# Early write-back of nine weight pieces, two lent weight slots, and LayerNorm sums on Pool in an eight-core encoder trunk

### What is the reference?

```python
# layer 0
z = rmsnorm(h, g0) @ even_w_in                        # 1024 -> 1536
ya = mixer_a(gelu(u), gelu(v), ...)                   # gating over 128 positions
yb = mixer_b(zb, w_pool, scale)                       # trailing means
h = h + concat(ya, yb) @ even_w_out
h = h + swiglu(rmsnorm(h), wg0, wu0, wd0)             # 1024 -> 2816 -> 1024
# layer 1
z = rmsnorm(h, g1) @ odd_w_in                         # 1024 -> 2560
c = causal_depthwise_conv(a * sigmoid(g), w_dw) + b_dw    # 31 taps, 512 channels
yc = silu(layernorm(c, ln_g, ln_b))                   # over the 512 channels
yd = bg * causal_depthwise_conv(cg * xin, d_w_dw)     # 3 taps
h = h + concat(yc, yd) @ odd_w_out
h = h + swiglu(rmsnorm(h), wg1, wu1, wd1)
out = rmsnorm(h, final_g)
```

### Which lines change?

`_keep_use` returns 0 instead of 1 or 2 for nine pieces: two of the three of `in0`, both of `out0`, the last three of `in1`, and two of the second half of the first down projection. They are written back at their first use. Two lent slots (unused tile buffers: half of `hb[2]`, and `acc`) join the five for the pieces at positions 7 to 43 and 7 to 21 of the order; `plan` gives each piece the slot that was used longest ago. In `ln_copies` Pool adds the four groups, and their squares, in f32 before one bf16 rounding, and one matmul with ones replaces four, twice. For the first tile the convolution gets four taps instead of five at each step of the up projection; the rest of the taps, the sums and `ln_rest` come later, within the two halves of the down projection.

```diff
+EXTRA = {5: (7, 43), 6: (7, 21)}
@@ def _keep_use(u):
     if u[1] in ("in0", "out0"):
-        return 1
+        return int(u == ("kn", "in0", None, 512, 512))
+    if u[1] == "in1" and u[3] >= 1024:
+        return 0
     if u[1] in ("in1", "out1"):
         return 1 + UNIT_AT[u] % 2
     if u[0] == "down" and u[1] == 0:
-        return int(u[3] > 0)
+        return int(u[2] == 0 and u[3] > 0)
@@ def _build(tpc, order, seen):
+    wring.append(hb[2][:, 2:4, :].rearrange("p b d -> p (b d)").bitcast(BF16))
+    wring.append(acc[:].rearrange("p c t -> p (c t)").bitcast(BF16))
+    def wkeys(s):
+        more = {5: [("h", 2, b, k) for b in (2, 3) for k in (0, 1)], 6: [("acc", c) for c in range(4)]}
+        return [("w", s, 0), ("w", s, 1)] + more.get(s, [])
+    slots, before = [], []
+    def plan(n):
+        last = {s: -1 for s in range(NSLOT)}
+        for pos in range(n):
+            for s, (a, b) in EXTRA.items():
+                if pos == a:
+                    last[s] = -1
+                if pos == b + 1:
+                    del last[s]
+            s = min(last, key=lambda k: last[k])
+            slots.append(s)
+            before.append(last[s])
+            last[s] = pos
@@ issue_load, use
-        s = pos % NSLOT
+        s = slots[pos]
@@ def lookahead():
-        while not hold and issued[0] < released[0] + NSLOT:
+        while not hold and issued[0] < len(units) and before[issued[0]] < released[0]:
@@ def ln_copies():
+        def add(out, a, b, reads, writes):
+            P.pool(lambda e: e.tensor_tensor(out=out, in0=a, in1=b, op=ALU.add), reads=reads, writes=writes)
+        f = [Fp[i][:, 0:T] for i in range(6)]
         for c in range(4):
-            P.act(lambda e, c=c: e.activation(out=hB[:, c, :], in_=acc[:, c, :], func=AF.Copy),
-                  reads=[("acc", c)], writes=B_KEYS)
-            P.act(lambda e, c=c: e.activation(out=hB[:, 4 + c, :], in_=acc[:, c, :], func=AF.Square),
-                  reads=[("acc", c)], writes=B_KEYS)
+            P.act(lambda e, c=c: e.activation(out=f[c], in_=acc[:, c, :], func=AF.Square),
+                  reads=[("acc", c)], writes=[kF(c)])
+        for c in (0, 2):
+            add(f[4 + c // 2], acc[:, c, :], acc[:, c + 1, :], [("acc", c), ("acc", c + 1)], [kF(4 + c // 2)])
+            add(f[c], f[c], f[c + 1], [kF(c), kF(c + 1)], [kF(c)])
+        add(hB[:, 0, :], f[4], f[5], [kF(4), kF(5)], B_KEYS)
+        add(hB[:, 1, :], f[0], f[2], [kF(0), kF(2)], B_KEYS)
 
     def ln_rest():
-        b1 = next_bank()
-        for c in range(4):
-            mm(psb[b1][:], ones[:], hB[:, c, :], c == 0, c == 3, ["ones"] + B_KEYS, b1)
-        b2 = next_bank()
-        for c in range(4):
-            mm(psb[b2][:], ones[:], hB[:, 4 + c, :], c == 0, c == 3, ["ones"] + B_KEYS, b2)
+        b1, b2 = next_bank(), next_bank()
+        mm(psb[b1][:], ones[:], hB[:, 0, :], True, True, ["ones"] + B_KEYS, b1)
+        mm(psb[b2][:], ones[:], hB[:, 1, :], True, True, ["ones"] + B_KEYS, b2)
@@ the loop over tiles
-            ffn_up([i + 1], 0, range(6) if i else range(JOINT + 1, 6), hook=lambda t, fc: pump(3 if i else 5))
-            pump(len(bg))
-            ln_copies()
-            ffn_down(i + 1, 0, 0)
-            ln_rest()
-            ffn_down(i + 1, 0, 1)
+            ffn_up([i + 1], 0, range(6) if i else range(JOINT + 1, 6), hook=lambda t, fc: pump(3 if i else 4))
+            if i:
+                pump(len(bg))
+                ln_copies()
+                ffn_down(i + 1, 0, 0)
+                ln_rest()
+                ffn_down(i + 1, 0, 1)
+            else:
+                ffn_down(i + 1, 0, 0, mid=lambda pi: pump(len(bg)))
+                ln_copies()
+                ffn_down(i + 1, 0, 1, mid=lambda pi: ln_rest() if pi == 0 else None)
```

More of the change, by code:

```diff
@@ L285, in _build @@
     dsem_names += [f"t{i}" for i in range(NHN)]
-    dsem_names += [f"{k}{i}" for i in range(NSLOT) for k in ("w", "k", "l")]
+    dsem_names += [f"{k}{i}" for i in range(NSLOT + len(EXTRA)) for k in ("w", "k", "l")]
     dsems = {n: es.enter_context(nc.semaphore(f"dsem_{n}")) for n in dsem_names}
@@ L311, in _build @@
     units = order["u"] if order is not None else []
+    plan(len(units))
     kept = {}
@@ L335, in issue_load @@
             P.dma("sp", lambda e, d=wring[s][:, 0:total], a=kept[u][0]: e.dma_start(out=d, in_=a.ap()), f"l{s}",
-                  reads=[("kept", u)], writes=[("w", s, 0), ("w", s, 1)])
+                  reads=[("kept", u)], writes=wkeys(s))
             return
         P.dma("pool", lambda e, d=wring[s][:, 0:total], a=w_d.ap()[UNIT_AT[u]][:, 0:total]: e.dma_start(out=d, in_=a),
-              f"w{s}", writes=[("w", s, 0), ("w", s, 1)])
+              f"w{s}", writes=wkeys(s))
     hold = []
     def lookahead():
-        while not hold and issued[0] < released[0] + NSLOT:
+        while not hold and issued[0] < len(units) and before[issued[0]] < released[0]:
             issue_load(issued[0])
@@ L351, in use @@
         seen["u"].append(u)
-        s = pos % NSLOT
+        s = slots[pos] if order is not None else 0
         lookahead()
@@ L361, in use @@
             P.dma("sp", lambda e, d=kt, a=wring[s][:, 0:total]: e.dma_start(out=d.ap(), in_=a), f"k{s}",
-                  reads=[("w", s, 0), ("w", s, 1)], writes=[("kept", u)])
+                  reads=wkeys(s), writes=[("kept", u)])
         views = [wring[s][:, off:off + k * n].rearrange("p (k n) -> p k n", k=k) for off, k, n in parts]
-        return views, [("w", s, 0), ("w", s, 1)]
+        return views, wkeys(s)
     def done(n=1):
```

### What does the profiler show before the change?

The page is one execution under the profiler, slowest core; times in us unless marked ns, Lnnn a source line. Parts: engine busy times, 40 slices in busy tenths (PEclk is TensorE's granted clock), DMA queues, the critical chain, the costliest instruction groups (busy, mean ns, idle before and its releaser), DMA issues.

```text
span 2712.2 us, 38710 instructions; the slowest of 8 cores (2693.3 to 2712.2 us)
## 1 busy us (share of the span) xinstructions
PE 2613.5 (96%) x13106; PEld 1241.2 (46%) x13106; DVE 1571.0 (58%) x2362; ACT 717.2 (26%) x1243; POOL 284.6 (10%) x512
## 2 busy tenths in 40 slices
PE   6999889998999999999999999999999999999998
PEld 3584534443444444444444444444444444444443
DVE  5422595772647736486447846388364864479722
ACT  4521113222233222322223222232223222231221
POOL 3101002111011100100101001011001001010000
PEclk9999999999999999999999999999999999999999
DMA  9397889999569865674647537476555646464352
GB/s 207 63 196 151 173 211 191 198 203 241 193 167 240 227 188 186 188 217 174 198 162 220 177 132 233 148 227 181 161 180 187 205 174 200 158 195 151 134 181 99
DMA packets 151728, 496.06 MB, mean 183 GB/s; under 512 B 85200, under 2 KB 85712, under 8 KB 108400
## 3 DMA queue, kind: packets, MB, share of 16 engines
q1 hardware_dynamic: 135120, 395.37, 44.2%
q0 software_dynamic: 16416, 98.23, 20.6%
HBM read 494.26 MB, written 63.96 MB: 206 GB/s over the span
## 4 chain that ended last, share of the span: by engine, by line
PE 81%; DMA 12%; DVE 3%; issue 3%; ACT 1%; POOL 0%; SPq 0%; DVEq 0%; POOLq 0%; ACTq 0%
PE ps L372 80%; DMA sb_wr<-w_units 5%; DMA kept<-sb_wr 5%; DVE sb_acc L911 1%; DMA sb_h<-x 1%; PE ps L455 1%; DVE sb_hnt L438 0%; POOL sb_rsd L416 0%; DVE sb_h L777 0%; ACT sb_hnt L430 0%; DMA sb_hA<-sb_hnt 0%; DVE sb_Fall L953 0%; DVE sb_stats L641 0%; DVE sb_Fall L996 0%; DVE sb_actT L804 0%
## 5 line engine op out<-in xcount | busy, mean ns | idle before, releaser
L372 PE MATMUL ps<-sb_hA,sb_wr 128*128 128x512 bf16 (+1 forms) x4480 | 873.3, 357 | 9.9 <-DMA sb_wr<-w_units 7.2
L372 PE MATMUL ps<-sb_hB,sb_wr 128*128 128x512 bf16 (+2 forms) x3232 | 705.4, 380 | 20.4 <-DMA sb_wr<-w_units 9.5
L911 DVE SCALAR_TENSOR_TENSOR sb_acc<-sb_hc,sb_cw,sb_acc 128x512 f32<-128x512 bf16 x960 | 665.1, 750 | 0.0
L372 PE MATMUL ps<-sb_wr,sb_actT 128*128 128x512 bf16 (+1 forms) x2876 | 637.5, 381 | 6.4 <-DVE sb_actT L804 5.1
L372 PEld LDWEIGHTS ps<-sb_hA,sb_wr 128*128 128x128 bf16 x4480 | 438.4, 98 | 438.0 <-issue 14.4
L372 PEld LDWEIGHTS ps<-sb_hB,sb_wr 128*128 128x128 bf16 x3232 | 314.6, 98 | 404.5 <-issue 41.3
L777 DVE TENSOR_TENSOR sb_h<-ps,sb_h 128x512 f32<-128x512 f32 (+1 forms) x260 | 166.9, 686 | 520.8 <-PE ps L372 520.5
L804 DVE TENSOR_TENSOR sb_actT<-ps,sb_Fall 128x512 bf16<-128x512 f32 (+2 forms) x376 | 248.1, 660 | 359.9 <-PE ps L372 326.5
L802 ACT ACTIVATE sb_Fall<-ps 128x512 f32<-128x512 f32 (+2 forms) x376 | 214.2, 571 | 915.8 <-PE ps L372 639.0
L372 PEld LDWEIGHTS ps<-sb_wr,sb_actT 128*128 128x128 bf16 (+1 forms) x2876 | 279.1, 98 | 353.2 <-issue 28.2
L430 ACT ACTIVATE sb_hnt<-sb_h 128x1024 bf16<-128x1024 f32 x161 | 168.9, 1051 | 359.9 <-DVE sb_h L777 353.8
(11 more groups left out here) (94 smaller groups left out, 925.8 us busy)
## 6 DMA issues: line engine op xcount, KB each, us to landing
sb_wr<-kept SPq DMA_DIRECT2D x232, 1024.0 KB, 6.6
sb_wr<-w_units POOLq DMA_DIRECT2D x67, 1024.0 KB, 18.4
sb_wr<-kept SPq DMA_DIRECT2D x50, 896.0 KB, 4.8
kept<-sb_wr SPq DMA_DIRECT2D x38, 1024.0 KB, 14.3
sb_g<-grow SPq DMA_DIRECT2D x38, 512.0 KB, 8.8
sb_h<-x SPq DMA_DIRECT2D x33, 512.0 KB, 10.4
out<-sb_h POOLq DMA_DIRECT2D x28, 512.0 KB, 4.2
sb_wr<-w_units POOLq DMA_DIRECT2D x14, 896.0 KB, 16.4
```

The lines of the kernel that those rows point to most:

```text
L372: P.pe(lambda e: e.matmul(out, lhsT, rhs, start=start, stop=stop), reads=reads, writes=[("ps", bank)])
L911: P.dve(lambda e: e.scalar_tensor_tensor(out=at, in0=src, scalar=col, in1=at, op0=ALU.mult, op1=ALU.add), reads=[("hc", c), "cw", ("acc", ...
```

### How fast was the old version?

| | |
|---|---|
| Time, median of 3 runs | 2715.85 us (2714.13 to 2720.14) |
| Profiled execution: its time, its span | 2713.76 us, 2712.2 us |
| PE busy | 2613.5 us, 96% of the span |
| DVE busy | 1571.0 us, 58% |
| ACT, POOL busy | 717.2 us, 284.6 us |
| HBM read, written | 494.26 MB, 63.96 MB |
| Cores, in the profiled execution | 2693.3 to 2712.2 us |

### What happened to the run time?

Change in run time: -1.7%.

The changed kernel takes 2671.68 us (median of four executions) against 2714.99 us before: ratio 0.9832, 95% interval 0.9802 to 0.9862, or about 45.6 us less. The other three took 2667.5, 2668.27 and 2675.09 us. The forecast was 2680 us. In the profiled execution (2675.09 us) the slowest core's span is 2673.5 us, 38.7 us shorter than before.

A forecast was written before the change was run, and what follows sets the result against it. TensorE was taken to bound the kernel nearly everywhere, with only the first 700 us leaving something to win. Gains of 10, 8, 18 and 5 us less a loss of 5 made 36 us less: 2680 us, range 2664 to 2704.

The forecast's parts named there:

- Weight loads, 18 us of TensorE's waits: First 700 us: nine w_units loads become loads of kept copies, lent slots start loads earlier; 18 of 27.1 us waits go.
- The ones-matmuls, 10.4 us: LayerNorm sums: ones-matmuls fall from eight to two for each of eight tiles, 48 in all; 10.4 us of TensorE work go.
- Four taps instead of five for each step of the first convolution, 8 us: First convolution: four taps for each step let the DVE keep up, so most of the 8.1 us of waits goes.
- The clock, 5 us: 400 to 700 us: with fewer gaps the granted clock drops less, a gain taken as 5 us.
- The sums on Pool, some 2 us lost twice, entered as 5: First and last odd tile: six adds of about 1 us, partly covered; TensorE may wait some 2 us twice, 5 subtracted.
- this queue as the way to a slower kernel, at 2735 us: Pool's queue of sums and slot-waiting weight loads delays loads and norms: about 2735 us; chance of slower 0.07.
- early writes that crowd the opening: Opening: early writes crowd it while Pool's queue delays loads and norms, together about 2735 us; chance of slower 0.07.

### Why was the prediction right?

The forecast was 36 us less, by four gains and one loss; about 45 us were measured, so it fell some 10 us short. The main cause is that nine weight pieces are written back as bf16 at their first use, as the forecast's largest term had it. That alone, on the kernel before, brought 26 us (ratio 0.9903, interval 0.9886 to 0.9921), and the whole change without it lost 24.7 us of its 45.6 (0.9923 against 0.9832). It takes f32 loads and writes out of the stretch from 400 to 700 us, where the DMA engines were full (shares 0.94 to 1.01 before; 0.78, 0.99 and 0.69 after): of the chain of work that ended last there, loads from w_units fell from 32% to 12% and the writes that hold slots from 13% to 5% as means of the cores. Which of the two counts for more no run shows.

- *Weight loads, 18 us of TensorE's waits.* The size was right: the mean wait on w_units over the cores fell by 18.6 us, from 23.5 to 4.9. That it came so close is in part luck, since the 18 was taken and not worked out. The forecast counted nine loads fewer and named the lent slots as a help. There are eleven fewer (11.28 MB less read), and the slots did little: with five slots again the wait was 6.6 us and the kernel at 0.9849, not told apart from 0.9832.
- *The ones-matmuls, 10.4 us.* The 48 matmuls are gone; PE shows 13,058 instead of 13,106. With the ScalarE copies and eight matmuls put back, the kernel was at 0.9863, 8 us longer than with the whole change; 10.4 us less the wait of 6.2 us on Pool that came with the sums would be 4 us. The intervals overlap, so the net is not settled.
- *Four taps instead of five for each step of the first convolution, 8 us.* The DVE wait of 8.1 us did vanish. What that is worth net is open: with five taps put back the timed runs are about 8 us longer, but the profiled spans only 1.5 us.
- *The clock, 5 us.* Its shortfall in the first 900 us fell from 13.3 to 7.2 us as a mean of the cores, or from 9.4 to 5.1 us if only TensorE's busy time counts. It can be why the write-backs are worth more than the waits that they remove: alone they took 16.4 us of waits out of the mean core and 21.9 us out of its span, and the mean granted clock rose from 0.9925 to 0.9944, 0.0019 of 2700 us or 5.1 us by estimate. The Trainium skill (TensorE: Matmul & The Clock Gate, "What's actually happening") has the two clock levels, 1.2 and 2.4 GHz; the trace agrees, with 11 matmuls in a stretch of 4 us at 0.50 and 20 at 0.97.
- *The sums on Pool, some 2 us lost twice, entered as 5.* Near in the sum, wrong in its parts. In the first tile TensorE waits 7.2 us on them on the slowest core (mean 6.2 us), and at the last odd tile none of its waits is on Pool (one of 3.4 us there is on ScalarE's last LayerNorm step; it is 2.7 us with the write-backs alone, without sums on Pool). The forecast charged the adds' own length, and that was near: Pool's timeline after (start us, us, idle before and its releaser) shows them 1.22 us apart.

```profile
408.39 0.53 POOL L366 DMA_DIRECT2D sb_wr<-w_units  x1 [17.08 <-DMA kept<-sb_wr]
408.93 1.27 POOL L1004 TENSOR_TENSOR sb_Fall<-sb_acc 128x512 f32<-128x512 f32 x1
410.15 1.27 POOL L1004 TENSOR_TENSOR sb_Fall<-sb_Fall 128x512 f32<-128x512 f32 x1
...
413.81 2.47 POOL L1004 TENSOR_TENSOR sb_hB<-sb_Fall 128x512 bf16<-128x512 f32 x2
```

What it left out of its sum stands in the first line. DVE's last tap ended by 400.77 us:

```profile
390.09 10.68 DVE L939 SCALAR_TENSOR_TENSOR sb_acc<-sb_hc,sb_cw,sb_acc 128x512 f32<-128x512 bf16 x16
```

The first add starts 8.2 us later, since ahead of it on Pool stands a weight load that waits for its slot's write to `kept`. TensorE starts at the end of the chain:

```profile
416.42 1.01 PE L400 MATMUL ps<-sb_hB,sb_ones 128*128 128x512 bf16 x2 [7.19 <-POOL sb_hB L1004]
```

With the write-backs at their old places the load was issued at 401.97 us on the slowest core, and TensorE waited 1.7 us. The mean wait was 6.2 us with the whole change, 2.8 us without the lent slots, 1.7 us without the early write-backs: early write-backs and slots set when the load, and so the sums behind it, could go. The forecast had this queue as the way to a slower kernel, at 2735 us; it happened, but at a cost of 4.5 us (6.2 less 1.7). The other half of that warning, early writes that crowd the opening, cost nothing: TensorE's waits in the first 100 us are 25.2 us before and 25.4 us after as means of the cores.

The terms as the traces of the mean core show them (18.6, 10.4, 8.5 and 4 to 6 us gained, 7 us lost) come to 35 to 37 us, close to the forecast of 36, and the mean span fell by 39.2 us; the rest, up to the 45.6 us of the timed slowest cores, is not accounted for.

Taking one part of the change back at a time cost 24.7 us (write-backs), 5 (slots), 8 (sums) and 8 us (taps). That these add up to the whole does not show that the parts are independent, for only the first is clear of its uncertainty, and the slots take 6.0 us off the mean wait on w_units beside late write-backs but 1.7 us beside early ones.

### What carries over to other kernels?

Where weights are cast on the way in, write the bf16 copy back at the first use if DMA has room there, and count loads saved by use, not by piece. Before adding prefetch slots, take traffic out of the stretch in which the transfers are the limit: here that took 12 to 16 us off the mean wait on loads, two more slots 2 to 6 us. On an engine that both issues loads and computes, do not queue a sum behind a load that waits for a slot: here that cost 4.5 us.

### What did the runs show of the hardware?

- A load of 1 MB of bf16 from f32 by Pool's queue took 18.4 us to landing before and 15.7 us after; the plain load of the bf16 copy by SyncE's queue took 6.6 and 6.3 us (medians).
- A load on Pool that waited 17.08 us for a write to `kept` held up the six adds behind it: the taps whose results they add had ended by 400.77 us, and the first add started at 408.93 us.
- Before the change, after TensorE's wait of 3.78 us that ended at 518.37 us, the granted clock was 0.50 in the next stretch of 4 us and a busy TensorE started 11 matmuls instead of 20. Nine matmuls at 3.45 us for sixteen are 1.9 us on top of the wait itself, by estimate.
- An f32 add of 128x512 takes 1.27 us on Pool (1.22 us from start to start), and DVE takes 0.69 us for a two-input f32 operation of this shape (the row below, kernel after). The Trainium skill (GPSIMD Engine Reference, "4.1 Engine selection") gives about twice the time for two-input operations on GpSimd; the trace agrees, at 1.8 times.

```profile
417.91 0.69 DVE L1022 TENSOR_TENSOR sb_Fall<-sb_Fall 128x512 f32<-128x512 f32 x1
```
